# A contiguous copy of queries and keys for the dilation-16 score products of an encoder block

## The chip, the cores and the metric

The kernel runs on all 8 cores of one Trainium2 chip, one sequence of the batch on each core, with no exchange between them. The metric is the device time of the slowest core in microseconds (us), the median of several runs.

## What is computed

The reference is one encoder layer: a combined projection, two attention branches side by side, a gated merge, and an expert-choice mixture of experts. The change touches the first branch alone, dilated window attention with 12 heads of 64 in three groups of four heads:

```
DIL_PAIRS = ((128, 1), (512, 4), (2048, 16))       # window, dilation d
R = (window // 2) // d                             # 64 on either side in every group
L = S // d                                         # S = 4096: L = 4096, 1024, 256
qs, ks, vs = token t -> (remainder r = t % d, place u = t // d)
s   = q . k * hd ** -0.5      for |u_k - u_q| <= 64 within one remainder
out = softmax(s) @ v ;  lse = log of the denominator
y_a = the three groups' outputs, weighted by softmax over lse
```

With dilation 16 a head's 4096 tokens fall into 16 remainders of 256 tokens each; attention stays within a remainder.

## The kernel before, in words

The program is written out by hand for each engine, with semaphores, as stages A and B (norm and projection), C (dilated attention), D (neighbourhood attention), E (merge), F (routing) and G (experts). Each engine runs its stages in order.

**Stage C.** Queries and keys lie transposed in DRAM (`qkT`, 64 rows to a head). C works by pairs of two heads, `pairs` = group 2, 1, 0 of head pair 0, then group 2, 1, 0 of head pair 1, which I call pairs 0 to 5; group 2 is dilation 16, so pairs 0 and 3 are the ones with dilation 16. `C_load_pair` on SP loads a pair's queries and keys as [128, 4096] bf16 tiles, in natural token order, into one of two buffers. Each pair has 16 items of 256 keys (`itemsC`, 96 in all); in pairs 0 and 3 an item is one remainder.

For item i TensorE (`C_pe`) issues four score products (L891): two key blocks of 128 for each of two heads, the heads on the two halves of the rows. Their operands are `k3`, `q3`, views of the loaded tiles with a step of d elements: 32 bytes from one element to the next with dilation 16, 8 bytes with dilation 4, contiguous (2 bytes) with dilation 1. The scores go to one of two PSUM tiles `sps`. ScalarE (`C_act`) takes the exponential into one of four tiles `pt` (L950). VectorE (`C_dve`) multiplies `pt` by a 0/1 window mask kept in SBUF (L1004; groups 1 and 2 only, group 0 adds a mask with L897 on TensorE). Three items later (`CLAG`) TensorE multiplies `pt` with the values and with ones (L922) and gathers windows of 512 tokens in `yd`. When a window is full VectorE takes it out of PSUM: L984 (group 2, a copy), L988 (group 1), L995 (group 0, with L974 and ScalarE's L958 and L962 to close it). In pairs 0 and 3 a window is two items. At items 50, 54, 58 and 62 ScalarE also takes the exponential of a bias table for stage D (L1112).

**Pool in stage C** (`C_pool`) does no arithmetic before the change. It waits until every store of stage B has landed, issues four bias loads (`D_load_bias`, L1106), and then, after every second window, one DMA that converts a piece of expert weights to bf16 in DRAM (`convert_next`, L234 or L236). Its last work of stage B is such a conversion, issued when the last projection product is done.

**SBUF.** Stage C's tiles stand partly where stage B's transposed activations `hT` stood (`M_HT`, 64 KB per partition); that space is free once the last projection product (`b_mm` at `NB`) is done.

Of the kernel before, what the change touches and what calls it, by code (L numbers as in the profile page):

```python
# [11 lines left out]
BF16 = mybir.dt.bfloat16  # L12
# [5 lines left out]
S = 4096  # L18
# [98 lines left out]
K = 1024  # L117

ARENA = 28320
M_HT = 0  # L120
# [4 lines left out]
M_W = 144 * K  # L125
M_S = 160 * K


def build_program():
# [5 lines left out]
    def dscr(name, shape, dt):  # L135
        return nc.dram_tensor(name, list(shape), dt, kind="Internal").ap()
# [20 lines left out]
    qkT_d = dscr("qkT", [2560, S], BF16)  # L157
# [7 lines left out]
    def at(name, off, shape, dtype):  # L165
        uid[0] += 1
        n = 4 if dtype in (F32, I32) else 2
        for k in shape[1:]:
            n *= k
        assert ARENA + off + n <= nc.sbuf_usable_end, (name, off, n)  # L170
        return nc.alloc_sbuf_tensor_at("sb%d_%s" % (uid[0], name), list(shape), dtype, offset=ARENA + off)

    def ring_at(name, off, n, shape, dtype):
        size = 4 if dtype in (F32, I32) else 2
        for k in shape[1:]:
            size *= k
        size = (size + 31) // 32 * 32
        return [at("%s%d" % (name, i), off + i * size, shape, dtype) for i in range(n)]
# [8 lines left out]
    with ExitStack() as es:  # L187
        def sem(name):
            return es.enter_context(nc.semaphore(name))

        def sems(name, n):
            return [sem("%s%d" % (name, i)) for i in range(n)]
# [35 lines left out]
        def convert(e, k):  # L228

            n, m, c = k // 24, k % 24 // 8, k % 8  # L230
            src = (wg_d, wu_d, wd_d)[m][PRE[n], c * 128:(c + 1) * 128, :]
            if m < 2:
                dst = wcv_d[n, m].rearrange("p c f -> (p c) f")[c * 128:(c + 1) * 128, :]
                e.dma_start(out=dst.rearrange("(a b) f -> a (b f)", b=2), in_=src.rearrange("(a b) f -> a (b f)", b=2)).then_inc(cv_st, 16)  # L234
            else:
                e.dma_start(out=wcv_d[n, m, :, c, :], in_=src).then_inc(cv_st, 16)  # L236
# [4 lines left out]
        def convert_next(e, n):  # L241
            for k in itertools.islice(conv_at, n):
                convert(e, k)
# [43 lines left out]
        b_mm = sem("b_mm")  # L287
# [57 lines left out]
        NB = len(itemsB)  # L345
# [412 lines left out]
        def B_stored(e):  # L758

            for k in range(NSTG):  # L760
                e.wait_ge(stg_st[k], 16 * c_st[k])
# [5 lines left out]
        ydsum = ring_at("ydsum", M_HT + 48 * K, 2, [128, 2, 512], F32)  # L767
        lnd = at("lndC", M_HT + 56 * K, [128, 512], F32)
        rdC = ring_at("rdC", M_HT + 58 * K, 2, [128, 512], F32)
        qD = [at("qD0", M_S, [128, S], BF16), at("qD1", M_W, [128, S], BF16)]  # L770
        kD = [at("kD0", M_S + 8 * K, [128, S], BF16), at("kD1", M_W + 8 * K, [128, S], BF16)]
        pt = ring_at("pt", M_S + 16 * K, 3, [128, 2, 512], BF16) + [at("pt3", M_HT + 62 * K, [128, 2, 512], BF16)]
        esC = ExitStack()
        yd = pring(esC, "yd", 2, [128, 2, 512], F32)
# [3 lines left out]
        qd_ld = sems("qd_ld", 2)  # L778
        c_s = sem("c_s")
        c_exp = sem("c_exp")  # L780
        c_win = sem("c_win")
        c_mul = sem("c_mul")
        c_yd = sem("c_yd")
        c_ln = sem("c_ln")
# [5 lines left out]
        pairs = [(g, hp) for hp in range(2) for g in (2, 1, 0)]  # L790
        itemsC = [(pi, r, jj) for pi, (g, hp) in enumerate(pairs) for r in range(GD[g]) for jj in range(S // GD[g] // 256)]
        NC_ = len(itemsC)
        end_c = {pi: max(n for n in range(NC_) if itemsC[n][0] == pi) + 1 for pi in range(6)}
        NWIN = 8 * 6

        CLAG = 3
        c_nmul = {}
        for n, (pi, r, jj) in enumerate(itemsC):
            c_nmul[n] = c_nmul.get(n - 1, 0) + (pairs[pi][0] != 0)

        def c_cols(n):

            pi, r, jj = itemsC[n]
            L = S // GD[pairs[pi][0]]
            return (64 if jj == 0 else 0), (448 if jj == L // 256 - 1 else 512)
# [17 lines left out]
        c_first, c_last = {}, {}  # L823
# [9 lines left out]
        def C_load_pair(e, pi):  # L833
            g, hp = pairs[pi]
            k_ = pi % 2
            row = (4 * g + 2 * hp) * 64
            if pi >= 2:
                e.wait_ge(c_s, end_c[pi - 2])
            e.dma_start(out=qD[k_][:], in_=qkT_d[row:row + 128, :]).then_inc(qd_ld[k_], 16)
            e.dma_start(out=kD[k_][:], in_=qkT_d[768 + row:768 + row + 128, :]).then_inc(qd_ld[k_], 16)  # L840

        def C_begin_loads(e):

# [22 lines left out]
        def C_pe(e):  # L866
            e.wait_ge(mask_ld, 16)
            e.wait_ge(b_ln, NQ)
            e.wait_ge(b_t2, ND)
            for i in range(NC_ + CLAG):  # L870
                if i < NC_:
                    pi, r, jj = itemsC[i]
                    g, hp = pairs[pi]
                    d = GD[g]
                    k_ = pi % 2
                    L = S // d
                    if i == 0 or itemsC[i - 1][0] != pi:
                        e.wait_ge(qd_ld[k_], 32 * (pi // 2 + 1))
                    if i >= 2:
                        e.wait_ge(c_exp, i - 1)  # L880
                    sp_ = sps[i % 2]
                    q3 = qD[k_][:].rearrange("p (u r) -> p r u", r=d)
                    k3 = kD[k_][:].rearrange("p (u r) -> p r u", r=d)
                    f, t = c_cols(i)
                    for a in range(2):
                        j = 2 * jj + a
                        q0, q1 = max(0, 128 * j - 64), min(L, 128 * j + 192)
                        o = 256 * a + q0 - (128 * j - 64)
                        for s_ in range(2):
                            bs = slice(64 * s_, 64 * s_ + 64)  # L890
                            ins = e.matmul(sp_[:, s_, o:o + q1 - q0], lhsT=k3[bs, r, 128 * j:128 * j + 128], rhs=q3[bs, r, q0:q1],  # L891
                                           start=(a == 0), stop=(g != 0 and a == 1))
                    if g == 0:
                        for s_ in range(2):
                            for hf in range(2):
                                ps_ = slice(64 * hf, 64 * hf + 64)
                                ins = e.matmul(sp_[ps_, s_, f:t], lhsT=cstb[:, B_IDENT + 64 * hf:B_IDENT + 64 * hf + 64],  # L897
                                               rhs=cstb[:, B_DMASK + f:B_DMASK + t], start=False, stop=True)
                    ins.then_inc(c_s, 1)
                n = i - CLAG  # L900
                if n >= 0:
                    pi, r, jj = itemsC[n]
                    g, hp = pairs[pi]
                    nblk = S // GD[g] // 128
                    if n == 0:
                        e.wait_ge(b_sig, NG)
                    if g == 0:
                        e.wait_ge(c_exp, n + 1)
                    else:
                        e.wait_ge(c_mul, c_nmul[n])  # L910
                    for k, (a, f, w, win, o) in enumerate(c_pieces(n)):
                        first, last = c_first[win] == (n, k), c_last[win] == (n, k)
                        if first and win >= 2:

                            e.wait_ge(c_yd, win - 1)
                        for is_den in (False, True):
                            bank = yd[win % 2][:, 1 if is_den else 0, :]
                            for s_ in range(2):
                                ps_ = slice(64 * s_, 64 * s_ + 64)
                                hc = (2 * hp + s_) * 64  # L920
                                lhsT = ones64 if is_den else Vg[g][:, r * nblk + 2 * jj + a, hc:hc + 64]
                                ins = e.matmul(bank[ps_, o:o + w], lhsT=lhsT, rhs=pt[n % 4][:, s_, f:f + w], start=first, stop=last)  # L922
                        if last:
                            ins.then_inc(c_win, 1)
# [87 lines left out]
            C_close_dve(e, NWIN - 1)  # L1012

        def C_pool(e):
            for h in range(4):
                if h == 0:
                    B_stored(e)
                D_load_bias(e, h)
            for w in range(3, NWIN, 2):
                e.wait_ge(c_win, w)  # L1020
                convert_next(e, 1)
                if w == 41:
                    for h in range(4, 8):
                        D_load_bias(e, h)

# [76 lines left out]
        def D_load_bias(e, h):  # L1104

            e.dma_start(out=Ep[h // 2][:, h % 2, 0:NA_ECOLS], in_=nabias_d[h]).then_inc(nb_ld[h // 2], 16)  # L1106
# [887 lines left out]
```

## Time and profile before

| what | value |
|---|---|
| three runs | 2165.23, 2163.37, 2206.99 us |
| median | 2165.23 us |
| the profiled execution's own time | 2157.3 us |
| span of its slowest core (core 1), first to last instruction | 2155.7 us |
| spans of the other cores | 2133.0 to 2155.0 us |

The profile is of one execution, read on its slowest core. Times in it count from the span's start. PE is TensorE, PEld its weight loads, DVE VectorE, ACT ScalarE, POOL the engine that the change uses, SP the engine that issues most loads. PEclk is the granted TensorE clock as a share of 2.4 GHz: 1.00 is 2.4 GHz, 0.50 is 1.2 GHz.

### The profile page before, as it was taken

To read this page: it belongs to the slowest core of one execution; us is meant where nothing else is said; L and a number is where in the kernel's file an instruction comes from. 1 tells how busy PE (TensorE), PEld (TensorE's weight loads), DVE (VectorE), ACT (ScalarE), POOL (GpSimd) and SP (SyncE) were. 2 spreads that over 40 slices of the span, in tenths; PEclk is the share of its full clock that TensorE was granted. 3 is DMA by queue.
4 is the path that set the end of the run, shared out by engine and by line. 5 is a ranking of instruction groups with operands and counts; after the bars stand their busy time and mean duration, and the time that the engine had idled before them with its cause. 6 is when DMAs were issued, how large, how long until landed. Compare 5 with 4: busy or idle time off the path is not lost.

```text
span 2155.7 us, 42124 instructions; the slowest of 8 cores (2133.0 to 2155.7 us)
## 1 busy us (share of the span) xinstructions
PE 1962.6 (91%) x14163; PEld 1079.4 (50%) x14163; DVE 988.7 (46%) x1691; ACT 1037.3 (48%) x1710; POOL 579.9 (27%) x688
## 2 busy tenths in 40 slices
PE   5999998999999988777799996479999999999997
PEld 4964443458444445544466664444444444444443
DVE  4558895451000067778777775653222232222211
ACT  5557777872333357799645556223222223222331
POOL 4336663111111110112243331123132222223221
PEclk9999999999999978989899998589999999999999
DMA  9649999999898695889977764919999899899993
GB/s 245 208 74 135 139 131 149 144 154 159 164 166 155 137 208 150 195 143 176 138 225 224 237 211 163 203 41 171 239 203 232 229 154 260 174 234 181 241 163 59
DMA packets 124831, 378.06 MB, mean 175 GB/s; under 512 B 14544, under 2 KB 41296, under 8 KB 107984
## 3 DMA queue, kind: packets, MB, share of 16 engines
q0 software_dynamic: 58688, 170.69, 52.7%
q1 hardware_dynamic: 65072, 192.11, 30.7%
q10 hardware_dynamic: 864, 12.58, 1.7%
q8 instruction: 120, 1.97, 0.4%
q14 instruction: 87, 0.71, 0.2%
HBM read 395.00 MB, written 157.29 MB: 256 GB/s over the span
## 4 chain that ended last, share of the span: by engine, by line
PE 74%; DVE 7%; DMA 6%; ACT 5%; issue 5%; POOL 1%; DVEq 0%; ACTq 0%; POOLq 0%; SPq 0%
PE ps_psA L511 17%; PE ps_psG L1821 10%; PE ps_psG L1799 10%; PE ps_psG L1805 10%; PE ps_psA L507 6%; PE ps_psX L1394 5%; PE ps_psE L1411 2%; DMA out<-sb_yst,sb_idx_all 2%; ACT sb_ptn L1188 2%; PE ps_sps L891 2%; PE ps_yd L922 2%; DMA sgT<-sb_stg 1%; PE ps_psE L1409 1%; PE ps_tpF L1382 1%; DMA qkT<-sb_stg 1%
## 5 line engine op out<-in xcount | busy, mean ns | idle before, releaser
L511 PE MATMUL ps_psA<-sb_hT,sb_wbf 128*128 128x512 bf16 x2304 | 528.0, 381 | 12.4 <-DVE sb_stg L679 7.9
L511 PEld LDWEIGHTS ps_psA<-sb_hT,sb_wbf 128*128 128x128 bf16 x2304 | 225.8, 98 | 277.0 <-issue 19.4
L1898 DVE TENSOR_TENSOR sb_actT<-sb_sa,ps_psG 128x512 bf16<-128x512 f32 x128 | 88.1, 688 | 477.5 <-PE ps_psG L1805 461.8
L1799 PE MATMUL ps_psG<-sb_xinT,sb_wgu 128*128 128x512 bf16 x1024 | 243.5, 381 | 1.1 <-DVE sb_xinT L1870 1.1
L1805 PE MATMUL ps_psG<-sb_xinT,sb_wgu 128*128 128x512 bf16 x1024 | 242.0, 379 | 0.3 <-ACT sb_yst L1861 0.3
L1845 ACT ACTIVATE sb_sa<-ps_psG 128x512 f32<-128x512 f32 x128 | 76.3, 597 | 315.0 <-PE ps_psG L1799 315.0
L1821 PE MATMUL ps_psG<-sb_wdn,sb_actT 128*128 128x512 bf16 x1024 | 224.9, 380 | 1.2 <-DVE sb_actT L1898 1.2
L1733 POOL DMA_INDIRECT out<-sb_yst,sb_idx_all x64 | 101.3, 1583 | 309.3 <-ACT sb_yst L1861 283.5
L1805 PEld LDWEIGHTS ps_psG<-sb_xinT,sb_wgu 128*128 128x128 bf16 x1024 | 100.2, 98 | 121.8 <-issue 1.5
L1821 PEld LDWEIGHTS ps_psG<-sb_wdn,sb_actT 128*128 128x128 bf16 x1024 | 99.9, 98 | 119.6 <-issue 3.3
L1799 PEld LDWEIGHTS ps_psG<-sb_xinT,sb_wgu 128*128 128x128 bf16 x1024 | 99.3, 98 | 119.7 <-issue 3.0
L1861 ACT ACTIVATE sb_yst<-ps_psG,sb_gate_all 128x512 f32<-128x512 f32 x128 | 87.8, 687 | 145.1 <-PE ps_psG L1821 132.5
L1004 DVE TENSOR_TENSOR sb_pt<-sb_pt,sb_cstb 128x768 bf16<-128x768 bf16 (+2 forms) x64 | 38.4, 606 | 254.7 <-ACT sb_pt L950 254.3
L507 PE MATMUL ps_psA<-sb_wbf,sb_hT 128*128 128x256 bf16 x1280 | 146.7, 274 | 6.4 <-DMA sb_wbf<-w_in 5.2
L622 ACT ACTIVATE sb_stg<-ps_psA 128x512 bf16<-128x512 f32 x128 | 76.0, 597 | 150.1 <-PE ps_psA L511 135.8
L507 PEld LDWEIGHTS ps_psA<-sb_wbf,sb_hT 128*128 128x128 bf16 x1280 | 130.6, 111 | 16.7 <-issue 7.4
L1723 POOL DMA_INDIRECT sb_xg<-h,sb_idx_all x64 | 70.1, 1095 | 247.7 <-DVE sb_idx_all L1672 207.2
L719 POOL TENSOR_TENSOR sb_t<-sb_qnb,sb_cosT 128x512 f32<-128x512 bf16 x96 | 112.1, 1168 | 75.0 <-DVE sb_stg L693 69.1
L1309 POOL TENSOR_TENSOR sb_mT<-sb_m,sb_m 128x256 bf16<-128x256 f32 x128 | 92.1, 728 | 145.8 <-DVE sb_m L1347 145.5
L1394 PE MATMUL ps_psX<-sb_WO,sb_mT 128*128 128x512 bf16 x512 | 115.6, 379 | 0.0
L640 ACT ACTIVATE sb_rstd<-sb_lnb 128x512 f32<-128x512 f32 x160 | 100.8, 630 | 30.6 <-DVE sb_stg L679 6.8
L628 ACT ACTIVATE sb_sqb<-ps_psA 128x512 bf16<-128x512 f32 x160 | 95.5, 597 | 40.8 <-PE ps_psA L511 34.8
(161 smaller groups left out, 3037.0 us busy)
## 6 DMA issues: line engine op xcount, KB each, us to landing
sb_wgu<-wcv SPq DMA_DIRECT2D x36, 1024.0 KB, 18.2
sb_xt<-x SPq DMA_DIRECT2D x64, 512.0 KB, 7.3
qkT<-sb_stg SPq DMA_DIRECT2D x80, 256.0 KB, 12.8
wcv<-w_gate POOLq DMA_DIRECT2D x72, 256.0 KB, 10.0
wcv<-w_up POOLq DMA_DIRECT2D x72, 256.0 KB, 7.8
wcv<-w_down POOLq DMA_DIRECT2D x72, 256.0 KB, 9.5
sb_wdn<-wcv SPq DMA_DIRECT2D x18, 1024.0 KB, 18.0
sgT<-sb_stg SPq DMA_DIRECT2D x64, 256.0 KB, 5.4
```

The source lines that it names most:

```text
L507: ins = e.matmul(ps[:, 0:CW], lhsT=tok(hT[:, c, :]), rhs=wb_[:, c, :], start=(c == 0), stop=(c == 7))
L511: ins = e.matmul(ps[:], lhsT=wb_[:, c, j * 128:(j + 1) * 128], rhs=hT[:, c, tb * 512:(tb + 1) * 512], start=(c == 0), stop=(c == 7))
L628: e.activation(out=sqb[q % 3][:], in_=ps[:], func=AF.Square).then_inc(b_sq, 1)
L640: e.activation(out=rstd[q % 2][:], in_=lnb[q % 2][:], func=AF.Exp, scale=-0.5).then_inc(b_rstd, 1)
L719: e.tensor_tensor(out=t1[d % 2][:], in0=qnb[d % 3][:], in1=cosT[:, tb * 512:(tb + 1) * 512], op=ALU.mult).then_inc(b_t1, 1)
L1309: e.tensor_tensor(out=mT[tb % 2][:, ob, hf * 256:(hf + 1) * 256], in0=m1[q % 2][:], in1=m2[q % 2][:], op=ALU.add).then_inc(e_mT, 1)
L1394: ins = e.matmul(psX[ch][:], lhsT=mT[tb % 2][:, c, a * 128:(a + 1) * 128], rhs=WO[:, c, ch * 512:(ch + 1) * 512], start=(c == 0), stop=(c ...
L1733: e.indirect_dma_start(out=out_d, out_offset=bass.IndirectOffsetOnAxis(ap=idx_all[:, x, sc:sc + 1], axis=0), in_=yst[sc][:], in_offset=Non ...
L1799: ins = e.matmul(pa[:], lhsT=wgu[2 * k_][:, c, fsl], rhs=xT[:, c, :], start=(c == 0), stop=(c == 7))
L1805: ins = e.matmul(pu[:], lhsT=wgu[2 * k_ + 1][:, c, fsl], rhs=xT[:, c, :], start=(c == 0), stop=(c == 7))
L1821: ins = e.matmul(psG[i % 5][:], lhsT=aT[:, fc, sc * 128:(sc + 1) * 128], rhs=wdn[k_][:, fc, ch * 512:(ch + 1) * 512], start=(fc == 0), sto ...
L1898: e.tensor_tensor(out=actT[x % 2][:, 4 * fh + fc, :], in0=sa[q % 3][:], in1=psG[i % 5][:], op=ALU.mult).then_inc(g_at, 1)
```

## The change

For each item of pairs 0 and 3 Pool copies the remainder's 256 queries and 256 keys out of the loaded tile into a contiguous [128, 2, 256] bf16 tile `run`, one of a ring of eight, which lies at `M_HT` + 40 KB to 48 KB. Queries and keys of a pair now lie in one tile `qkD`, so that one instruction of 512 elements per partition takes both. TensorE's four score products of such an item wait for the copy (`c_run`) and read `run`. Pool's other work in stage C is put into the same loop over items: a conversion now comes at the item `c_last + CLAG + 4` with its old wait, and the store wait and the four bias loads come ahead of the copy of item 9. The copies wait for the last projection product, for the loads of the pair, and, from the ninth on, for the scores that last read the ring's slot.

```diff
-        qD = [at("qD0", M_S, [128, S], BF16), at("qD1", M_W, [128, S], BF16)]
-        kD = [at("kD0", M_S + 8 * K, [128, S], BF16), at("kD1", M_W + 8 * K, [128, S], BF16)]
+        qkD = [at("qkD0", M_S, [128, 2, S], BF16), at("qkD1", M_W, [128, 2, S], BF16)]
+        run = ring_at("run", M_HT + 40 * K, 8, [128, 2, 256], BF16)
...
+        n_run, run_item = {}, {}
+        for n, (pi, r, jj) in enumerate(itemsC):
+            if pairs[pi][0] == 2:
+                n_run[n] = len(n_run) + 1
+                run_item[n_run[n]] = n
...
-            e.dma_start(out=qD[k_][:], in_=qkT_d[row:row + 128, :]).then_inc(qd_ld[k_], 16)
-            e.dma_start(out=kD[k_][:], in_=qkT_d[768 + row:768 + row + 128, :]).then_inc(qd_ld[k_], 16)
+            e.dma_start(out=qkD[k_][:, 0, :], in_=qkT_d[row:row + 128, :]).then_inc(qd_ld[k_], 16)
+            e.dma_start(out=qkD[k_][:, 1, :], in_=qkT_d[768 + row:768 + row + 128, :]).then_inc(qd_ld[k_], 16)
...
+                    if g == 2:
+                        e.wait_ge(c_run, n_run[i])
                     f, t = c_cols(i)
+                    run_ = run[(n_run[i] - 1) % 8] if g == 2 else None
...
-                            ins = e.matmul(sp_[:, s_, o:o + q1 - q0], lhsT=k3[bs, r, 128 * j:128 * j + 128], rhs=q3[bs, r, q0:q1],
+                            ins = e.matmul(sp_[:, s_, o:o + q1 - q0], lhsT=run_[bs, 1, 128 * j:128 * j + 128] if g == 2 else k3[bs, r, 128 * j:128 * j + 128],
+                                           rhs=run_[bs, 0, q0:q1] if g == 2 else q3[bs, r, q0:q1],
                                            start=(a == 0), stop=(g != 0 and a == 1))
...
         def C_pool(e):
-            for h in range(4):
-                if h == 0:
+            steps = list(range(3, NWIN, 2))
+            for i in range(NC_ + CLAG + 5):
+                if i == 9:
                     B_stored(e)
-                D_load_bias(e, h)
-            for w in range(3, NWIN, 2):
-                e.wait_ge(c_win, w)
-                convert_next(e, 1)
-                if w == 41:
-                    for h in range(4, 8):
+                    for h in range(4):
                         D_load_bias(e, h)
+                while steps and c_last[steps[0] - 1][0] + CLAG + 4 <= i:
+                    w = steps.pop(0)
+                    e.wait_ge(c_win, w)
+                    convert_next(e, 1)
+                    if w == 41:
+                        for h in range(4, 8):
+                            D_load_bias(e, h)
+                if i < NC_ and i in n_run:
+                    pi, r, jj = itemsC[i]
+                    if n_run[i] == 1:
+                        e.wait_ge(b_mm, NB)
+                    if r == 0:
+                        e.wait_ge(qd_ld[pi % 2], 32 * (pi // 2 + 1))
+                    if n_run[i] > 8:
+                        e.wait_ge(c_s, run_item[n_run[i] - 8] + 1)
+                    e.tensor_copy(out=run[(n_run[i] - 1) % 8][:], in_=qkD[pi % 2][:].rearrange("p b (u r) -> p r b u", r=16)[:, r]).then_inc(c_run, 1)
```

## Rows read from the trace of the kernel before

**Rows 1.** The page of the slowest core: busy time by engine.
```profile
PE 1962.6 (91%) x14163; PEld 1079.4 (50%) x14163; DVE 988.7 (46%) x1691; ACT 1037.3 (48%) x1710; POOL 579.9 (27%) x688
```
**Rows 2.** Windows of stage C, pairs 0, 1 and 3; columns as its first line.
```profile
core 1: us, PE busy (x) PEld busy (x) DVE busy (x) ACT busy (x) POOL busy (x), PEclk, DMA share, GB/s
755.80:780.70 24.90, 23.26 (x221) 12.91 (x220) 14.35 (x21) 14.40 (x18) 3.63 (x7) 0.59 0.95 196
780.70:805.10 24.40, 19.39 (x322) 11.65 (x316) 17.99 (x25) 15.76 (x17) 1.95 (x4) 0.86 0.98 218
...
833.00:860.60 27.60, 24.90 (x280) 13.85 (x276) 22.34 (x28) 22.57 (x28) 1.95 (x4) 0.67 0.45 115
```
**Rows 3.** Timeline of PE, pair 0 and pair 1's first scores: start, us, instruction.
```profile
763.00 0.90 PE L891 MATMUL ps_sps<-sb_qD,sb_kD 64*128 64x192 bf16 x4
763.83 0.37 PE L922 MATMUL ps_yd<-sb_pt,sb_Vg 128*64 128x192 bf16 x2
...
764.61 0.90 PE L891 MATMUL ps_sps<-sb_qD,sb_kD 64*128 64x192 bf16 x4
...
780.75 0.56 PE L891 MATMUL ps_sps<-sb_qD,sb_kD 64*128 64x192 bf16 x4
781.24 0.37 PE L922 MATMUL ps_yd<-sb_pt,sb_Vg 128*64 128x192 bf16 x2
```
**Rows 4.** Timeline of PE at full clock: pair 2 (contiguous), then pair 3.
```profile
807.37 0.39 PE L891 MATMUL ps_sps<-sb_qD,sb_kD 64*128 64x256 bf16 x4
807.69 0.62 PE L897 MATMUL ps_sps<-sb_cstb 128*64 128x512 bf16 x4
...
836.77 0.90 PE L891 MATMUL ps_sps<-sb_qD,sb_kD 64*128 64x192 bf16 x4
...
838.12 0.90 PE L891 MATMUL ps_sps<-sb_qD,sb_kD 64*128 64x192 bf16 x4
```
**Rows 5.** Groups by line and shape, 755 to 783 us: busy, mean ns, idle before.
```profile
L950 ACT ACTIVATE sb_pt<-ps_sps 128x768 bf16<-128x768 f32 x16 | 12.8, 811 | 10.1 <-PE ps_sps L891 10.1
L1004 DVE TENSOR_TENSOR sb_pt<-sb_pt,sb_cstb 128x768 bf16<-128x768 bf16 x16 | 8.9, 558 | 238.4 <-ACT sb_pt L950 238.1
L984 DVE COPY sb_ydacc<-ps_yd 128x1024 f32<-128x1024 f32 x7 | 8.5, 1218 | 0.0
```
**Rows 6.** Groups by line and shape on POOL: its arithmetic nearest to the copy.
```profile
L719 POOL TENSOR_TENSOR sb_t<-sb_qnb,sb_cosT 128x512 f32<-128x512 bf16 x96 | 112.1, 1168 | 75.0 <-DVE sb_stg L693 69.1 <-DVE sb_qnb L679 5.7
L567 POOL TENSOR_SCALAR sb_xn<-sb_xt,sb_rr 128x1024 bf16<-128x1024 f32 x32 | 35.8, 1118 | 52.5 <-ACT sb_rr L483 47.8 <-PE ps_tp L582 4.5
L1593 POOL CAST sb_vals<-sb_cst 128x512 bf16<-128x512 f32 x1 | 1.7, 1721 | 0.0
...
L1598 POOL TENSOR_TENSOR sb_r<-sb_affT,sb_vals 128x512 f32<-128x512 f32 x1 | 1.3, 1330 | 0.1
L1591 POOL CAST sb_iob<-sb_cst 128x129 bf16<-128x129 f32 x1 | 0.4, 351 | 0.0
```
**Rows 7.** Timelines of POOL and of DVE in stage B, 236 to 239 us.
```profile
236.59 2.84 POOL L719 TENSOR_TENSOR sb_t<-sb_qnb,sb_cosT 128x512 f32<-128x512 bf16 x2
...
236.59 0.69 DVE L693 TENSOR_TENSOR sb_stg<-sb_t,sb_t 128x512 bf16<-128x512 f32 x1 [0.17 <-DVE sb_t L688]
...
238.78 1.19 DVE L693 TENSOR_TENSOR sb_stg<-sb_t,sb_t 128x512 bf16<-128x512 f32 x1 [0.24 <-DVE sb_t L688]
```
**Rows 8.** Timeline of POOL at the start of stage C.
```profile
756.41 0.49 POOL L234 DMA_DIRECT2D wcv<-w_gate  x1 [2.96 <-PE ps_psA L511]
763.14 2.14 POOL L1106 DMA_DIRECT2D sb_Ep<-nabias  x4 [6.24 <-DMA sgT<-sb_stg]
```
**Rows 9.** Timelines of PE and DVE at pair 2's end, and of PE at pair 4's start.
```profile
827.07 0.20 PE L922 MATMUL ps_yd<-sb_pt,sb_cstb 128*64 128x64 bf16 x2
...
828.12 0.69 DVE L974 TENSOR_TENSOR sb_yAT<-sb_ydsum,sb_rdC 128x512 bf16<-128x512 f32 x1 [0.27 <-ACT sb_rdC L962]
...
860.63 0.57 PE L891 MATMUL ps_sps<-sb_qD,sb_kD 64*128 64x192 bf16 x4
```

More of the change, by code:

```diff
@@ L781, in build_program @@
         c_win = sem("c_win")
+        c_run = sem("c_run")
         c_mul = sem("c_mul")
@@ L881, in C_pe @@
                     sp_ = sps[i % 2]
-                    q3 = qD[k_][:].rearrange("p (u r) -> p r u", r=d)
-                    k3 = kD[k_][:].rearrange("p (u r) -> p r u", r=d)
+                    q3 = qkD[k_][:, 0, :].rearrange("p (u r) -> p r u", r=d)
+                    k3 = qkD[k_][:, 1, :].rearrange("p (u r) -> p r u", r=d)
+                    if g == 2:
+                        e.wait_ge(c_run, n_run[i])
                     f, t = c_cols(i)
+                    run_ = run[(n_run[i] - 1) % 8] if g == 2 else None
                     for a in range(2):
```

## The prediction

> **What bounds the kernel now.** I read the busy times first: TensorE is busy for 1962.6 of 2155.7 us [rows 1], each engine runs the stages in order, and so a stage that ends later on TensorE delays all that follows. Second, the windows of stage C. In pair 0 TensorE is busy for 23.26 of 24.90 us at a mean granted clock of 0.59 of 2.4 GHz, while VectorE and ScalarE have 14.35 and 14.40 us of work; pair 3 has 24.90 of 27.60 us at 0.67, with 22.34 and 22.57 on the two others [rows 2]. The dilation-4 pair between them holds 0.86. So TensorE bounds pair 0, and in pair 3 three engines are near each other. Third, the timeline. In pair 0 an item takes 764.61 - 763.00 = 1.61 us: 0.83 from the first score product to the first value product, then 0.78 of value products at the granted 1.2 GHz [rows 3]. At 2.4 GHz, in pair 3, the four score products show the same 0.90 us, and an item takes 838.12 - 836.77 = 1.35 [rows 4]. Score time does not follow the clock, so what it waits for is not the array. Contiguous operands of 256 columns, more than the 192 here, take 807.69 - 807.37 = 0.32 us at 2.4 GHz [rows 4]; those with an 8-byte step and 192 columns take 781.24 - 780.75 = 0.49 at 1.2 GHz [rows 3]. The 32-byte step is what costs, and the change removes it.
>
> **What is removed on TensorE.** 32 items, each at most 0.83 - 0.49 = 0.34 us at the lower clock or 0.83 - 0.32 = 0.51 at the higher. I take the 8-byte row for the lower clock, though a contiguous run may be shorter. TensorE alone could then do an item in 0.78 + 0.49 = 1.27 us at 1.2 GHz, or about 0.84 at 2.4. If nothing else bound, that would be 16 x 0.34 = 5.4 us in pair 0. VectorE is late next: one mask product of 0.558 and half a window copy of 1.218, that is 1.17 us an item, 18.7 for a pair; ScalarE needs 0.81 [rows 5].
>
> **What is added on Pool: the length C of one copy.** No row shows a Pool copy of 512 bf16 elements read at a 32-byte step. From below: 129 contiguous elements take 0.351 us and 1024 take 1.118 [rows 6], so 512 would take 0.351 + 383 x 0.767 / 895 = 0.68. From above: a cast of 512 elements written at a 10-byte step takes 1.72. Between them, the two-input operation that reads one operand at a 10-byte step (L1598) takes 1.33, against 1.17 for L719 with no such step. I take C = 1.3, by L1598, the row nearest in what it reads, and keep 0.7 and 1.72 as the ends.
>
> The Trainium skill (GPSIMD Engine Reference, section Performance pitfalls for Q7 kernels) speaks against the change: reading SBUF at a step above 8 bytes costs about 2.9 cycles an element instead of 1.9. At its 1.2 GHz that is an estimate of 512 x 2.9 / 1.2 = 1.24 us before any fixed part, and the sum below would come out 2 us lower with it.
>
> **What the copy collides with.** In stage B one VectorE product of two SBUF operands (L693, 0.69 us) and Pool's product (L719, 1.16) start together at 236.59: Pool's two take 2.84 us instead of 2.33, so the first was held for about 0.5. At 238.78 the order is the other way: L693 starts while Pool is at work and takes 1.19 instead of 0.69 [rows 7]. The two do not share, one waits for the other, less some 0.14 us of overlap. The mask product L1004 also has two SBUF operands, and the copy reads SBUF, so each of the two waits for the other: per item C + 0.558 - 0.14 = C + 0.42. The window copy L984 reads PSUM and can run beside the copy. With C = 1.3 the pair Pool plus mask product takes 1.72 us an item, more than TensorE's 1.61 of before; VectorE's 1.17 fits within it, and so does TensorE at either clock. The pace passes from TensorE to Pool.
>
> **Pair 0, summed.** Pool's last conversion of stage B ends at 756.90 [rows 8]; the first copy starts then, where TensorE before started its first score at once at 755.8. Up to the last copy Pool has 16 C, about 13 mask products in its way (the first come late, the last three come after) for 13 x 0.42 = 5.5, the four bias loads 2.14, which now stand between copies 8 and 9, and one conversion 0.49 [rows 8]. Their store wait costs nothing: the stores had landed by 763.14 and copy 9 comes after 770. Then 0.49 for the last scores. Pair 1 starts at 756.9 + 16 C + 5.5 + 2.1 + 0.5 + 0.5 = 765.5 + 16 C, against 780.75 [rows 3]. With C = 1.3 that is 786.3, 5.6 us later. The bias itself is not needed before pair 3.
>
> **Pair 3, summed.** Here Pool starts early: its loop reaches copy 48 when TensorE has done item 41's value products, at 827.07 [rows 9], 6 us ahead of the first score; the ring holds eight, so it never stops Pool, and the pair's loads were issued before pair 2's end. From there: 16 C, 13 mask products 5.5, four closing products L974 of pair 2, which also have two SBUF operands (0.69 - 0.14 each, 2.2 together), four conversions 2.0, last scores 0.5. Pair 4 starts at 837.3 + 16 C = 858.1 with C = 1.3, against 860.63 [rows 9]: 2.5 us earlier. It can't gain much more, for VectorE has 22.34 and ScalarE 22.57 us of work in these 27.6; 5 us is the most. The closing products wait for copies at pair 2's end; that cost is inside the sum, for Pool ends the pair.
>
> **The sum.** +5.6 - 2.5 = 3.1 us. Pool does nothing new elsewhere and no other stage changes. The profiled execution took 2157.3 us, so 2160.4 of its kind; the median of the runs is 7.9 above that execution, and the forecast of the median is 2165.2 + 3.1 = 2168.3 us. In general the change is 32 C - 38.5, with pair 3 held to -5 and pair 0 to -4 (VectorE's 18.7 and the later start against 24.9).
>
> **The rivals.**
> *A short copy (the other side: faster).* If one-input operations with a step run near the contiguous rate, C lies under 1.2, where 32 C - 38.5 is zero: that is the point from which it decides. At C = 1.0 it gives +0.8 - 5 = -4, at 0.7 -4 - 5 = -9, hence 2156 to 2165. For it: 0.68 by the contiguous rows, and L1598's step adds only 0.16. Against: the 10-byte cast, and that 32 bytes is further than any of these. The same page of the Trainium skill (section Engine selection) calls one-input operations on this engine roughly line-rate; the time by that is the 2156 of this rival.
> *A long copy.* At C = 1.6 the sum is +10.4 + 2.3 = 12.7, at 1.72 it is 16.5: 2178 to 2182. For it: the casts of 512 elements, the only one-input rows with a step. Against: theirs is on the write side.
> *No exclusion between the bf16 mask product and the copy.* Then both pairs lose the 5.5: pair 0 ends level (+0.1), pair 3 meets its floor of -5: 2160. For it: rows 7 have f32 operands. Against: the same form of instruction, two SBUF inputs.
> *The step is not what the scores wait for,* and the change doesn't do what it says: scores stay at 0.83. Since Pool paces both pairs anyway, the time is then that of my forecast within 2 us; against it stand rows 4.
> *The clock.* With TensorE idle for part of each item it may stay at 1.2 GHz some items longer into pairs 1 and 4, at the 1.61 - 1.35 = 0.26 us an item that the lower clock costs [rows 3, 4]: 1 or 2 us, inside the range.
>
> **How the numbers follow.** Forecast (C from 1.15 to 1.5, exclusion) 0.42; short copy 0.28; long copy 0.17; no exclusion 0.10; the step blameless 0.03. The time is the forecast's, 2168.3. The range takes in C from 0.7 (-9) to 1.72 (+16.5) with 1 to 3 us for the runs' own spread: 2155 to 2184. Over the forecast's own case it is -2 to +9.5, so 2163 to 2175. A change of 2% is 43 us, about what a measurement of this kernel tells from no change; all of pairs 0 and 3 is 52.5 us. Faster by that would need nearly all of it, 0.01; slower would need C near 2.5, beyond every row, 0.03; within 2% 0.96.
>
> **What would show it.** The copies' own duration decides: 1.3 us where no mask product meets them. Right: in pair 0 an item every 1.7 us, TensorE waiting for Pool ahead of each group of scores, the group down from 0.90 to about 0.55 us, mask products of up to 1.7 instead of 0.56 or copies longer by 0.42, and pair 1's first score some 30 us after the last projection product. Wrong: copies under 1.2 us with TensorE or VectorE at work without waits for Pool; mask products and copies that overlap at their normal lengths; score groups still at 0.90; or a pair 3 that ends later than before.

## The result, and the profile after

The changed kernel takes 2180.72 us (median of 5 runs), the one before 2165.23: the ratio is 1.0065, interval 1.004 to 1.0091. It is slower by 15.5 us, where 3.1 were forecast. That lies within 2%, and its interval leaves out no change at all. In some executions the cores of one die show a lower granted clock and take longer; ratios and intervals here compare the others alone.

The page of the slowest core, now core 2, answers to [rows 1]: TensorE has 13 us less work, VectorE 26 more, though no VectorE instruction was added.

```profile
span 2179.2 us, 42215 instructions; the slowest of 8 cores (2149.5 to 2179.2 us)
PE 1949.7 (89%) x14163; PEld 1077.0 (49%) x14163; DVE 1014.5 (47%) x1691; ACT 1037.5 (48%) x1710; POOL 613.8 (28%) x720
```

The windows of the pairs on that core answer to [rows 2]; the second is pair 1, the last pair 3.

```profile
core 2: us, PE busy (x) PEld busy (x) DVE busy (x) ACT busy (x) POOL busy (x), PEclk, DMA share, GB/s
764.20:792.80 28.60, 16.81 (x220) 11.23 (x220) 26.01 (x21) 13.83 (x17) 18.95 (x21) 0.57 0.78 178
792.80:816.40 23.60, 18.66 (x322) 10.90 (x320) 19.57 (x26) 15.64 (x17) 1.95 (x4) 0.93 0.98 230
...
845.40:881.80 36.40, 19.23 (x280) 13.41 (x280) 34.55 (x28) 21.97 (x28) 14.95 (x17) 0.58 0.34 85
```

TensorE, busy for 23.26 of 24.90 us in pair 0 before, now is for 16.81 of 28.60. VectorE's busy time went from 14.35 to 26.01 with the same 21 instructions. The next three views say why. First Pool's timeline, pair 0 and then pair 3:

```profile
762.91 9.39 POOL L1047 COPY sb_run<-sb_qkD 128x512 bf16<-128x512 bf16 x9
772.25 2.15 POOL L1129 DMA_DIRECT2D sb_Ep<-nabias  x4
774.37 3.55 POOL L1047 COPY sb_run<-sb_qkD 128x512 bf16<-128x512 bf16 x3
...
835.46 1.13 POOL L1047 COPY sb_run<-sb_qkD 128x512 bf16<-128x512 bf16 x1 [0.24 <-DMA sb_qkD<-qkT]
841.98 0.49 POOL L234 DMA_DIRECT2D wcv<-w_up  x1 [5.39 <-PE ps_yd L933]
842.46 4.29 POOL L1047 COPY sb_run<-sb_qkD 128x512 bf16<-128x512 bf16 x4
...
860.15 0.49 POOL L234 DMA_DIRECT2D wcv<-w_up  x1 [5.74 <-PE ps_sps L901]
860.63 4.24 POOL L1047 COPY sb_run<-sb_qkD 128x512 bf16<-128x512 bf16 x4
```

VectorE's timeline over the same places (L1015 is the mask product, L985 the closing product):

```profile
766.79 12.02 DVE L1015 TENSOR_TENSOR sb_pt<-sb_pt,sb_cstb 128x768 bf16<-128x768 bf16 x5 [235.03 <-ACT sb_pt L961]
...
843.99 3.32 DVE L985 TENSOR_TENSOR sb_yAT<-sb_ydsum,sb_rdC 128x512 bf16<-128x512 f32 x1 [0.21 <-ACT sb_rdC L973]
...
860.41 5.35 DVE L1015 TENSOR_TENSOR sb_pt<-sb_pt,sb_cstb 128x768 bf16<-128x768 bf16 x2
```

And TensorE's:

```profile
764.16 0.34 PE L901 MATMUL ps_sps<-sb_run 64*128 64x192 bf16 x4 [2.25 <-POOL sb_run L1047]
...
767.64 0.50 PE L901 MATMUL ps_sps<-sb_run 64*128 64x192 bf16 x4 [0.20 <-ACT sb_pt L961]
772.86 0.37 PE L933 MATMUL ps_yd<-sb_pt,sb_Vg 128*64 128x192 bf16 x2 [4.72 <-DVE sb_pt L1015]
```

The first mask product could start at 766.8. Pool was then at the fourth of nine copies one behind the other, and the mask product did not get in before any of the five that followed: it finished at 772.72, just after the ninth copy, when Pool had gone on to its bias loads. TensorE stood still for 4.72 us for it. In pair 3 a closing product that arrives at 843.99 takes 3.32 us instead of 0.69 and ends with a run of four copies, and two mask products take 5.35 us over the next run of four. The runs in pair 3 have a cause of their own: a conversion waits for a window, `c_win` (5.39 and 5.74 us in front of it; the name in brackets is inferred from semaphore events), the copies behind it in Pool's program wait too, and then come all at once.

The scores did get shorter: 0.50 us a group at 1.2 GHz and 0.34 at 2.4, against 0.90 at both [rows 3, 4].

To set the experiments side by side, this table takes the profiled execution of each kernel and gives, as the median over its eight cores, the time from the first score product of a pair to that of the next (pair 0 from the last projection product; stage C from there to its last value product). In the stages ahead of C, which all but two of these kernels leave alone, the same count goes from 750.4 to 756.2 us from one execution to the next, so C itself is the sharper measure, and the whole time of the slowest core the blunter one.

| kernel | pair 0 | pair 1 | pair 2 | pair 3 | stage C | longest mask product, any core |
|---|---|---|---|---|---|---|
| before | 25.2 | 22.9 | 30.2 | 27.7 | 158.0 | 0.69 |
| the change | 31.3 | 23.8 | 28.7 | 34.0 | 171.6 | 5.93 |
| e1 copies, unused | 32.8 | 25.8 | 30.1 | 36.8 | 179.5 | 7.72 |
| e2 contiguous, no copies | 17.7 | 26.0 | 30.1 | 22.4 | 149.6 | 0.69 |
| e3 paced | 28.1 | 24.4 | 29.1 | 28.6 | 162.9 | 1.51 |
| e4 no mask product | 21.9 | 24.1 | 29.4 | 27.2 | 156.3 | 0.69 |
| e7 contiguous copy | 23.6 | 23.7 | 29.7 | 27.0 | 156.6 | 2.91 |
| e8 queries only | 24.5 | 23.8 | 27.6 | 28.0 | 158.2 | 3.07 |
| e9 conversions moved | 31.3 | 23.7 | 32.2 | 25.9 | 167.1 | 5.94 |
| e10 queries, paced | 23.5 | 24.3 | 30.6 | 25.3 | 155.3 | 2.13 |
| e12 as e10, conversions moved | 23.7 | 24.1 | 29.0 | 25.8 | 158.3 | 2.12 |
| e6 layout, output at a step | 17.4 | 25.8 | 30.7 | 22.5 | 150.5 | 0.69 |
| e11 layout, inputs at a step | 17.8 | 26.2 | 31.4 | 22.1 | 149.2 | 0.69 |

The change costs 13.6 us in stage C: 6.1 in pair 0, 6.3 in pair 3 and about 1 in the other four together.

### The profile page after: what moved, and what is told of

Its sections match the earlier page's. It is cut to its first block, busy times and chain, and to the rows that moved or that the text cites. A ratio compares the mean times of both kernels' runs of the same rounds, so it can differ in the third digit from the quotient of the medians.

```text
span 2179.2 us, 42215 instructions; the slowest of 8 cores (2149.5 to 2179.2 us)
## 1 busy us (share of the span) xinstructions
PE 1949.7 (89%) x14163; PEld 1077.0 (49%) x14163; DVE 1014.5 (47%) x1691; ACT 1037.5 (48%) x1710; POOL 613.8 (28%) x720
## 3 DMA queue, kind: packets, MB, share of 16 engines
q1 hardware_dynamic: 65072, 192.11, 30.6%
## 4 chain that ended last, share of the span: by engine, by line
PE 68%; DMA 9%; DVE 8%; issue 6%; ACT 6%; POOL 3%; DVEq 0%; ACTq 0%; POOLq 0%; SPq 0%
PE ps_psA L511 15%; PE ps_psG L1828 9%; PE ps_psG L1822 9%; PE ps_psG L1844 8%; PE ps_psA L507 6%; PE ps_psX L1417 5%; DMA out<-sb_yst,sb_idx_all 4%; PE ps_psE L1434 2%; ACT sb_ptn L1211 2%; POOL sb_t L719 2%; DMA sgT<-sb_stg 2%; PE ps_yd L933 1%; DMA qkT<-sb_stg 1%; PE ps_psE L1432 1%; PE ps_tpF L1405 1%
## 5 line engine op out<-in xcount | busy, mean ns | idle before, releaser
L1015 DVE TENSOR_TENSOR sb_pt<-sb_pt,sb_cstb 128x768 bf16<-128x768 bf16 (+2 forms) x64 | 61.9, 988 | 245.4 <-ACT sb_pt L961 245.1
## 6 DMA issues: line engine op xcount, KB each, us to landing
sb_wgu<-wcv SPq DMA_DIRECT2D x36, 1024.0 KB, 18.5
```

## The experiments

**e2: the gain alone.** The kernel before, reading 256 contiguous tokens, with no copies. It leaves out the selection of the remainder, so it computes something else and is no version to use.

```diff
-lhsT=k3[bs, r, 128 * j:128 * j + 128], rhs=q3[bs, r, q0:q1],
+lhsT=kD[k_][bs, 256 * r + 128 * j:256 * r + 128 * j + 128] if g == 2 else k3[bs, r, 128 * j:128 * j + 128],
+rhs=qD[k_][bs, 256 * r + q0:256 * r + q1] if g == 2 else q3[bs, r, q0:q1],
```

> The gain alone: the kernel before, with the dilation-16 score products reading 256 contiguous tokens instead of a remainder's 256 (so it leaves out the selection of the remainder), and no copies. Theory A (the 32-byte step is what the scores wait for, and TensorE bounds pair 0): the group of four scores falls from 0.90 us to about 0.5, pair 0 from 24.9 us to 20 or 21, pair 3 from 27.6 to 24 or 25, the whole 7 to 9 us faster than before. Theory B (the step is blameless): groups stay at 0.90 and the time at 0.

Stage C falls by 8.4 us; theory A holds and pair 0, at 17.7, does better than expected. The window of pair 0 on core 1, columns as in [rows 2]:

```profile
749.05:768.89 19.84, 12.91 (x221) 8.90 (x220) 13.60 (x21) 13.99 (x18) 3.64 (x7) 0.87 0.96 215
```

The granted clock is 0.87 where the same core had 0.59 over pair 0 before [rows 2], and TensorE, VectorE and ScalarE lie near each other: TensorE no longer bounds the pair. Pair 1 is 3.1 us longer than before, so part of what pairs 0 and 3 gain (12.8 together) is given back; VectorE has 18.5 to 20.7 us of work in it on the eight cores, where it had 18.0 to 18.1, and more was not followed up. Over whole runs the medians differ by 3.8 us (2158.46 and 2162.24), less than expected, and the ratio is 0.9984 (0.994 to 1.0028): even a free gather can hardly be told from no change.

**e1: the cost alone.** The copies as in the change, with TensorE on the strided tile and not waiting for them. Two waits that are not shown keep the tiles safe: the loads of pairs 2 and 5 wait for the copies out of their buffer, and a copy waits for the one eight before it; TensorE waits for no load in stage C of the slowest core.

```diff
-                    if g == 2:
-                        e.wait_ge(c_run, n_run[i])
...
-lhsT=run_[bs, 1, 128 * j:128 * j + 128] if g == 2 else k3[bs, r, 128 * j:128 * j + 128],
-rhs=run_[bs, 0, q0:q1] if g == 2 else q3[bs, r, q0:q1],
+lhsT=k3[bs, r, 128 * j:128 * j + 128],
+rhs=q3[bs, r, q0:q1],
```

> The contention alone: the copies run as in the change, but TensorE reads the strided tile as before and does not wait for them, so nothing is gained by them. R: nine copies in a row still keep the mask products out (6 us or more for the longest), pair 0 takes 5 us or more over its 25.2 of before and pair 3 3 us or more over its 27.7, stage C 168 us or more instead of 158. S (turns of one copy and one mask product): no mask product over 1.7 us, stage C within 3 us of before, since TensorE's 1.61 us an item covers 1.11 + 0.42.

Stage C takes 179.5 us, 21.5 over before. The mask product by its source line (duration in ns: least, median, most):

```profile
L1015 DVE TENSOR_TENSOR sb_pt<-sb_pt,sb_cstb x64: 540/616/7706, 762.3 to 906.6; 128x768 bf16<-128x768 bf16 x32, 128x896 bf16<-128x896 bf16 x16, 128x1024 bf16<-128x1024 bf16 x16
```

S allowed 1.7 us, and the longest is 7.7. The whole has one undisturbed execution, 2187.29 us, so the stages carry this reading. TensorE waited for no copy here, so the 21.5 us come from what the copies do to the other engines. The change gets back 179.5 - 171.6 = 7.9 of them by its contiguous operands, near e2's 8.4.

**e3: a gap between copies.**

```diff
+                    if n_run[i] > 3 and pairs[itemsC[i - 3][0]][0] == 2:
+                        e.wait_ge(c_mul, c_nmul[i - 3])
                     e.tensor_copy(out=run[(n_run[i] - 1) % 8][:], ...
```

> The change, with each copy waiting also for the mask product of three items before, so that Pool has no run of copies without a gap. Theory R (a run of back-to-back copies keeps VectorE's mask product out until the run ends): no mask product longer than about 1.6 us where it was up to 5.9, pair 0 at 1.5 to 1.7 us an item, 25 to 28 us from its first score, pair 3 at 27 to 29; the whole 4 to 8 us over before, against 15 for the change. Theory S (copy and mask product take turns, and the loss is the sum of the two lengths): the added wait can only cost, 15 us over before or more.

An added wait makes stage C shorter: 162.9 us instead of 171.6. The whole is 1.0056 of before (1.0005 to 1.0107), which can't be told from the change's ratio. By the stages S falls, and R's numbers for the pairs hold. Pool's timeline, with the mask product named as what ended its idle time:

```profile
768.87 1.12 POOL L1049 COPY sb_run<-sb_qkD 128x512 bf16<-128x512 bf16 x1 [0.54 <-DVE sb_pt L1015]
770.54 1.31 POOL L1049 COPY sb_run<-sb_qkD 128x512 bf16<-128x512 bf16 x1 [0.55 <-DVE sb_pt L1015]
```

and the mask product of the same kernel:

```profile
L1015 DVE TENSOR_TENSOR sb_pt<-sb_pt,sb_cstb x64: 540/617/1498, 762.3 to 890.0; 128x768 bf16<-128x768 bf16 x32, 128x896 bf16<-128x896 bf16 x16, 128x1024 bf16<-128x1024 bf16 x16
```

In these rows copy and mask product take turns, at 1.12 + 0.54 = 1.66 us an item, just over TensorE's 1.61 of before. That is the state of affairs that the prediction had taken for granted in the change.

**e4: no mask product.** The mask product of the dilation-16 pairs is left out, so that keys outside the window count too; TensorE waits for the exponential instead (`c_nmul`, the wait of the value products and VectorE's loop with `pairs[...][0] == 1` for `!= 0`).

> The change, leaving out VectorE's mask product in the dilation-16 pairs. Both R and S say that the copies then run unhindered at 1.1 us: pair 0 bound by TensorE at 1.27 us an item or so, 21 to 23 us from its first score; pair 3 a few us under its 27.6 of before, held only by the closing products of pair 2; the whole 2 to 6 us faster than before. A theory by which the loss comes from Pool's own pace, from the granted clock or from the conversions' new place would leave it 8 to 15 us slower than before.

Pair 0 takes 21.9 us with the same copies; stage C is 15.3 us under the change's and 1.7 under before, just short of the 2 to 6 expected; over whole runs the ratio is 1.0004 (0.9977 to 1.0032). So neither Pool's pace nor the late start holds pair 0 at 31.3. Pair 3, at 27.2, is not the few us under before that I expected: the conversions and the closing products are still there, and the copies now hold those, the longest for 8.37 us instead of 0.69. How much each costs was not tried apart.

**e9: pair 3 without conversions between its copies.**

```diff
-                while steps and c_last[steps[0] - 1][0] + CLAG + 4 <= i:
+                while steps and c_last[steps[0] - 1][0] + CLAG + 4 <= i and not 48 <= i < 64:
```

> The change with no conversion between the copies of pair 3 (they come after item 64). If pair 3's loss (34.0 us instead of 27.7) comes from Pool being stopped by a conversion's wait for a window and then copying three or four items in one run, pair 3 falls to 28 to 31 us and no mask product in it is held for more than two copies once the ring is full. If the loss is the sum of the lengths of copies and mask products, pair 3 gains the 2 us of the four conversions only.

Pair 3 goes from 34.0 to 25.9 us, 8.1 where the four conversions themselves are 2, and under the 28 to 31 expected. There is one execution of this kernel (2163.21 us), hence no interval. Pool's timeline on core 3 now has a stop of TensorE's making, the ring being full, in front of short runs:

```profile
846.63 1.13 POOL L1047 COPY sb_run<-sb_qkD 128x512 bf16<-128x512 bf16 x1 [8.98 <-PE ps_sps L901]
848.96 4.34 POOL L1047 COPY sb_run<-sb_qkD 128x512 bf16<-128x512 bf16 x3 [1.20 <-PE ps_sps L901]
```

The three copies of the second row take 1.44, 1.43 and 1.58 us, back to back, instead of 1.1 each: here a VectorE product got in before every one of them. So R, as I had put it, is too strong: a run of copies can hold VectorE until it ends, but need not. The change has a case of it too: on all eight cores the twelfth copy, last of its run of three, took 1.47 to 1.49 us, and a mask product ended within it.

Pair 2, on the other hand, is longer by 3.5, since Pool now fills the ring of eight while VectorE closes pair 2. The eight cores run one program and divide over this. First Pool and VectorE (L985, the closing product) on core 3, then Pool and VectorE on core 6:

```profile
829.22 8.43 POOL L1047 COPY sb_run<-sb_qkD 128x512 bf16<-128x512 bf16 x8
830.70 7.51 DVE L985 TENSOR_TENSOR sb_yAT<-sb_ydsum,sb_rdC 128x512 bf16<-128x512 f32 x1 [0.16 <-DVE sb_ydsum L1006]
```

```profile
830.55 14.88 POOL L1047 COPY sb_run<-sb_qkD 128x512 bf16<-128x512 bf16 x12 [2.44 <-DMA sb_qkD<-qkT]
833.22 1.14 DVE L985 TENSOR_TENSOR sb_yAT<-sb_ydsum,sb_rdC 128x512 bf16<-128x512 f32 x1 [0.21 <-ACT sb_rdC L973]
```

On cores 1 to 4 a closing product is held for 7.51 to 7.57 us, over the rest of a run of eight, and pair 2 takes 34.1 to 36.7 us; on cores 0, 5, 6 and 7 no closing product takes over 1.6 us, and pair 2 takes 27.6 to 30.4. Pair 2 spreads by itself too (26.9 to 32.7 us over the cores before the change), so the whole gap can't be put down to the hold; and why one run holds a product and another lets it in, no run shows. Stage C nets 4.5, of 13.6.

**e8, e10, e12: queries only.** The keys, the stationary operand, are read at the step; then with e3's wait; then with e9's move as well.

```diff
-lhsT=run_[bs, 1, 128 * j:128 * j + 128] if g == 2 else k3[bs, r, 128 * j:128 * j + 128],
+lhsT=k3[bs, r, 128 * j:128 * j + 128],
...
-out=run[(n_run[i] - 1) % 8][:], in_=qkD[pi % 2][:].rearrange("p b (u r) -> p r b u", r=16)[:, r]
+out=run[(n_run[i] - 1) % 8][:, 0, :], in_=qkD[pi % 2][:, 0, :].rearrange("p (u r) -> p r u", r=16)[:, r]
```

> The change with the queries alone copied, 256 elements; the keys, TensorE's stationary operand, are read at the 32-byte step. If the moving operand alone pays for the step, the group of scores is about as short as with both (0.5 us) and the copy takes 0.6 to 0.7 us instead of 1.1, so that R gives held mask products of about 3.5 us instead of 5.9 and a time 4 to 9 us over before. If the stationary operand pays too, the group lies near 0.7 and weight loads lengthen from 102 ns.

> Queries alone copied, and each copy waiting for the mask product of three items before. R: mask products under 1.2 us, pair 0 22 to 24 us (24.5 without the wait, 25.2 before), pair 3 25.5 to 27 us (28.0, 27.7), stage C 153 to 156 instead of 158.0, and the whole 2 to 5 us faster than before. If the added wait costs more than the runs of copies, as a theory of plain sums has it, stage C is at 158 or over.

> Queries alone copied, each copy waiting for the mask product of three items before, and no conversion between the copies of pair 3. If the two remedies add (stage C was 155.3 us with the first alone, against 158.0 of before and 171.6 of the change), pair 3 falls from 25.3 to 23 or 24 us and stage C to 153 to 155; the whole 3 to 6 us faster than before, 0.2% or so. If pacing already took what the move gives, stage C stays at 155.

The copy by its source line in e8:

```profile
L1047 POOL COPY sb_run<-sb_qkD x32: 626/652/1067, 760.2 to 860.2; 128x256 bf16<-128x256 bf16 x32
```

Half the elements, 0.65 us for 1.11, and the longest mask product 3.07. The score products, at the lower clock and then at the higher:

```profile
764.50 0.54 PE L901 MATMUL ps_sps<-sb_run,sb_qkD 64*128 64x192 bf16 x4 [0.15 <-POOL sb_run L1047]
771.27 0.38 PE L901 MATMUL ps_sps<-sb_run,sb_qkD 64*128 64x192 bf16 x4
```

A group takes 0.54 and 0.38 us, against 0.50 and 0.34 with both copied and 0.90 with neither: the moving operand pays nearly all, the stationary one 0.04 a group. The keys' weight loads take 0.15 us, where contiguous ones take 0.09 to 0.12. Stage C is at 158.2, level with before, and the whole at 1.0007 (0.9989 to 1.0026), where 4 to 9 us over before had been expected. With the wait (e10) it is 155.3, 2.7 under before, as expected, though the longest mask product, 2.1, was not under 1.2; e10's own runs gave no interval. The two remedies don't add: pair 3 stays at 25.8 in e12, where 23 or 24 was expected, and stage C is at 158.3, with pairs 4 and 5 longer (24.2 and 31.4, against 22.5 and 29.3 in e10), which was not followed up; the whole 1.0006 (0.9994 to 1.0019).

**e7: what the step costs Pool.** The change, copying 256 contiguous tokens; like e2 it leaves out the selection of the remainder.

```diff
-in_=qkD[pi % 2][:].rearrange("p b (u r) -> p r b u", r=16)[:, r]
+in_=qkD[pi % 2][:, :, 256 * r:256 * r + 256]
```

> The change with Pool copying 256 contiguous tokens of queries and keys (so it leaves out the selection of the remainder): what the 32-byte step adds to the copy's 1.11 us. If one-input copies run near the contiguous rate of 0.68 us that was worked out from the rows of before, the copy takes 0.65 to 0.75 us; if the step costs nothing on this engine, 1.1. Stage C by R: shorter runs of copies, so 162 to 168 us at 0.7, 171 at 1.1.

```profile
L1047 POOL COPY sb_run<-sb_qkD x32: 604/618/979, 758.7 to 857.7; 128x512 bf16<-128x512 bf16 x32
```

That is 0.62 us against the change's 1.11: the step costs 0.49. With short copies stage C is 156.6, under before, and under the 162 that I expected at least; there is one execution of it (2154.22 us), hence no interval.

**e6, e11: the order made in stage B.** No copies; the last sum of the rotary step writes tokens ordered by remainder, and the store to DRAM goes in runs of 128 bytes (`hf` is the half of the staging tile). TensorE reads contiguously, as in e2. The sum with `-` is e6's, stepping through the output (its expectation calls it a step of the operands, which it was not); the one with `+` is e11's, stepping through the inputs:

```diff
 e.tensor_tensor(
-    out=stg[...].rearrange("p (r u) -> p u r", u=64)[:, 32 * hf:32 * hf + 32, :],
-    in0=t1[d % 2][:].rearrange("p (u r) -> p u r", r=16), in1=t2[d % 2][:].rearrange("p (u r) -> p u r", r=16), op=ALU.add)
+    out=stg[...].rearrange("p (r u) -> p r u", u=64)[:, :, 32 * hf:32 * hf + 32],
+    in0=t1[d % 2][:].rearrange("p (u r) -> p r u", r=16), in1=t2[d % 2][:].rearrange("p (u r) -> p r u", r=16), op=ALU.add)
```

> No copies at all: stage B writes the dilation-16 queries and keys ordered by remainder, VectorE by the view of its last sum (its operands are read at a 64-byte step) and the store to DRAM in runs of 128 bytes, so that stage C's loads bring contiguous remainders. Stage C as in the run without copies, 149 to 151 us instead of 158. Stage B pays if VectorE's sum lengthens at its step or if 16 stores of small pieces delay the weights' loads: 0 to 4 us. The whole 4 to 9 us faster than before.

> The stage-B layout once more. In the first try stage C fell to 150.5 us as expected, but VectorE's last sum of the rotary step took 2.46 us instead of 0.70, and stage B grew by 47 us; my text called its step one of the operands, while the edit had it on the output (128 bytes from one element to the next). Here the output is written in runs of 32 elements and the two f32 operands are read at a 64-byte step. If only writes pay for a step on VectorE, the sum stays near 0.70, stage B as before, and the whole is 6 to 9 us faster than before. If reads pay as writes do, the sum takes 2 us or more and the whole is again 30 to 45 us slower.

Groups by line of stage B, e6:

```profile
L695 DVE TENSOR_TENSOR sb_stg<-sb_t,sb_t 128x512 bf16<-128x512 f32 x32 | 78.6, 2456 | 7.0 <-POOL sb_t L724 4.2 <-DVE sb_t L688 2.8
```

and e11, where L698 is the same sum with no step:

```profile
L698 DVE TENSOR_TENSOR sb_stg<-sb_t,sb_t 128x512 bf16<-128x512 f32 x64 | 44.5, 695 | 13.5 <-POOL sb_t L724 12.2 <-DVE sb_t L688 1.3
L695 DVE TENSOR_TENSOR sb_stg<-sb_t,sb_t 128x512 bf16<-128x512 f32 x32 | 34.7, 1083 | 7.0 <-POOL sb_t L724 6.6 <-DVE sb_t L688 0.3
```

Both bring stage C to what e2 showed (150.5 and 149.2). e6 loses it over again in stage B, which grows by 47 us (the whole 1.0158, 1.0124 to 1.0193), since its sum takes 2.46 us. In e11 it takes 1.08, neither of the two numbers I gave, for 0.70: 32 x 0.39 = 12 us more work on an engine that partly has room for it. The time ahead of stage C is 756.2 us, 4.6 over before, but the change's own is as much with stage B untouched, so these 4.6 can't be put down to the sum. The whole is 1.0008 (0.9976 to 1.0039): no loss, and no gain that can be measured. I found no version that beats the kernel before beyond the spread.

## Why the prediction was right, and where it was wrong

The sign, the range (2155 to 2184) and the 2% class hold; the size does not: 15.5 us, five times 3.1. The time lies outside the 2163 to 2175 of the forecast's own case, and inside the 2178 to 2182 of the long-copy rival, though the copy was short. That sign and range hold is in good part luck, as the next points show.

*TensorE bounds pair 0, and the 32-byte step is why.* Right (e2). The size of the removal was right as well: four scores in 0.50 us at 1.2 GHz and 0.34 at 2.4. That the granted clock would rise without the step I had not seen.

*C = 1.3 us.* Measured 1.11, so under 1.2, the point from which the short-copy rival should have decided. By my formula pair 0 is then +2.5 and pair 3 at its floor of -5, together -2.5 us: with the right duration the prediction would have been a small gain, and the wrong sign. Its two errors worked against each other, by luck. The estimate from the Trainium skill's rule (GPSIMD Engine Reference, Performance pitfalls for Q7 kernels) was 1.24 us before any fixed part, also too much; the measured 1.11 stands. Its difference of one cycle an element for a step over 8 bytes, an estimate of 512 / 1.2 = 0.43 us, is near the 0.49 of e7.

*"Each of the two waits for the other: per item C + 0.42."* This is the step that failed. Exclusion there is (e1, e4), but not by turns. I read it off rows 7, where after one Pool instruction the next had to wait, and took it that a waiting mask product gets in after the copy that is running. In the change it mostly gets in after the last of a run of copies: 12 us for five mask products, where five turns are 5 x 1.53 = 7.7, and one held for 5.93 where the prediction named 1.7 as the most. e3 makes the turns by force and lands at 1.66 us an item and 28.1 us for pair 0; the change has 31.3.

*Pair 0: 5.6 us later.* Measured 6.1, and not for my reasons. At C = 1.11 the sum gives 2.5, and the other 3.6 I put down to the runs of copies; e3, which breaks them up, lies 3.2 under the change. The late start was as summed, 1.1 us and the first copy, together TensorE's wait of 2.25 us.

*Pair 3: 2.5 us earlier.* Measured 6.3 us later, which the prediction had itself named as a sign of being wrong. The term that was wrong was "four conversions 2.0": it holds their issue time and not their waits. Each waits for a window that TensorE has yet to finish, and the copies stand behind it in Pool's program, so Pool is not steady: on core 2 it makes one copy at 835.46, ten us ahead of the first score, then waits and makes four in a run from 842.46. Taken out (e9), pair 3 is 8.1 us shorter and 1.8 under before, which is near my forecast for it; but pair 2 is then 2.0 over before, so that even there the two together gain nothing. A closing product, which the sum counts with 0.55 us in Pool's way, was itself held there for up to 7.57 us.

*The rivals.* A short copy: C was short, and the kernel slower all the same, so its condition was met and its price wrong. No exclusion: refuted by e1. The step blameless: refuted by e2. The Trainium skill's rule (SBUF — State Buffer, Who interferes with whom) has a VectorE instruction with two SBUF inputs and a Pool instruction that reads SBUF contend, whoever is first holding the shared access for its whole instruction; the trace agrees (mask products of 5.93 us instead of 0.56). What it shows beyond one instruction is that a run of Pool instructions can go on uninterrupted, for up to 7.7 us in e1, and that in e9 other runs were interrupted at every copy.

## What to carry to other kernels

Before you give Pool a row of SBUF work, look at which VectorE instructions with two SBUF inputs fall beside it, and take as the worst price the longest run of Pool instructions that can form, not one of them; a ring that lets Pool run ahead makes these runs longer, and a wait that makes it take turns can be worth more than it costs. When work is put behind a wait on an in-order engine, the wait's length counts, not the instruction's, and after it comes a burst. And try the layout at the producer before a copy at the consumer, but count the producer's own step; here the better form (e11) lost nothing that could be measured, and gained nothing.

## What the runs showed of the hardware

- Pool kept a two-input VectorE product out over the last five of nine copies in a row in the change (5.93 us), the last six in e1 (7.7) and, on four cores of e9, the last six of eight (7.5). It did not always: on the other four cores of e9, with the same program, such products were let in between back-to-back copies. Whether the order of arrival, the arbitration or the way in which copies are queued decides was not tried apart. With a wait that left Pool idle for some 0.5 us between copies (e3) the longest such product took 1.60 us.
- Matrix products with a 32-byte step on both operands took 0.90 us for four of 192 columns at either clock, contiguous ones 0.50 at 1.2 GHz and 0.34 at 2.4, and 0.54 and 0.38 with the step on the stationary operand alone (e8); the granted clock of pair 0 was 0.55 to 0.62 on the eight cores before and 0.80 to 1.00 in e2.
- A two-input f32 sum on VectorE of 512 elements took 0.70 us, 1.08 with both inputs at a 64-byte step, and 2.46 with the output at a 128-byte step.
- A Pool copy of 512 bf16 elements took 0.62 us contiguous and 1.11 read at a 32-byte step.
